# Prompt attention scores of six query tiles in three single-pass products of rounded halves, with the halves made on ScalarE and GpSimd

## The chip, the cores and the metric

The kernel runs on one core of a Trainium2 chip. The metric is the device time of one execution in microseconds, the median of several runs. TensorE multiplies matrices, VectorE, ScalarE and GpSimd work element by element, SyncE (SP) issues the transfers. Each engine has its own queue of instructions and works through it in order; engines wait for each other by semaphores.

## The reference, cut to what matters

One step of a two-layer decoder trunk for a prompt of 1024 tokens and 32 sample tokens. Layer 0 has sparse attention: an indexer picks up to 256 keys for every query, and the queries attend to these alone. In float32:

```python
def sparse_attend(q, k_sel, v_sel, valid):
    B, Q = q.shape[:2]
    qg = q.reshape(B, Q, N_KV_HEADS, N_HEADS // N_KV_HEADS, HEAD_DIM)
    s = jnp.einsum('bqgrd,bqngd->bqgrn', qg, k_sel).astype(jnp.float32) * (HEAD_DIM ** -0.5)
    s = jnp.where(valid[:, :, None, None, :], s, -jnp.inf)
    p = jax.nn.softmax(s, axis=-1).astype(v_sel.dtype)
    o = jnp.einsum('bqgrn,bqngd->bqgrd', p, v_sel)
    return o.reshape(B, Q, N_HEADS * HEAD_DIM)
```

There are 16 query heads and 4 heads of keys and values, of 64 elements each. The kernel computes all scores up to the diagonal and masks those that were not picked, which gives the same sum.

## The kernel before

The prompt's queries are cut in eight tiles of 128; tile i sees L = 128 (i + 1) keys. A **pair** n = 8 i + t is tile i with two of the 16 heads, t being a slab of 128 rows in which two heads lie, 64 rows each (g = 0, 1). There are 64 pairs, in order; pairs 0 to 7 have 128 keys and pairs 56 to 63 have 1024.

For one pair TensorE makes the scores of both heads (`pe_scores`, L1855), VectorE adds the mask and finds the row's extreme (`dve_min`, L1942), ScalarE takes the exponential and its sum (`act_exp`, L1986), VectorE inverts the sum (`dve_inv`, L1949), GpSimd scales the probabilities by it, head 0 and then head 1 (`pool_att`, L2023), TensorE transposes them (`pe_turn`, L1866 for the first four blocks of keys, L1871 for the others), ScalarE and VectorE copy the transposed blocks out (`act_turned` L1993, `dve_turned` L1957), TensorE multiplies by the values (`pe_values`, L1884), and ScalarE and VectorE store the result as a rounded half and the rest (`act_out` L1998 in `hhi`, `dve_out` L1963 in `hlo`).

The order on each engine is written out by hand. With four slots for probabilities, scores run LA = 3 pairs ahead. TensorE's iteration n is turn(n, 0), values(n - 1), turn(n, 1), scores(n + 3) and then, up to pair 25, one or two chunks of a matrix for the second layer's conditioning (`pe_pair_chunks`, L1897), whose weights come in by transfers in the meantime. ScalarE's iteration n is copy(n, 0), exponential(n + 2, 0), out(n - 1), copy(n, 1), exponential(n + 2, 1) and small copies of the chunks. GpSimd's iteration n is the scaling of pair n. VectorE makes the masks of the tiles in the first 28 pairs (`dve_masks_at`), one or two steps in each.

A product of two float32 operands (`F32`) takes several passes through the array; operands rounded to `F32R` take one. The dense products of the kernel (`product`, L595) use this: an operand is split in a rounded half (`hhi`, `uhi`) and the rest (`hlo`, `ulo`), and three single-pass products, high by high, high by low and low by high, are added up. `split_hi` (ScalarE, L580) and `split_lo` (GpSimd, L587) make the halves of the weights, in rings `uhi` and `ulo` of four slots. The attention scores are float32 products: queries from `hhi` as float32 (the last slab from `xn`), keys from `kT`.

The first four weights of the output projection, which follows the attention, are split during it: by ScalarE behind its iterations 49, 52, 55 and 58, by GpSimd behind its iterations 50, 53, 56 and 59.

Of the kernel before, what the change touches and what calls it, by code (L numbers as in the profile page):

```python
# [7 lines left out]
F32 = mybir.dt.float32  # L8
# [3 lines left out]
ACT = mybir.ActivationFunctionType  # L12
ALU = mybir.AluOpType
AX_X = mybir.AxisListType.X

P = 128
D = 1024
KT = D // P
SEQ = 1024
# [5 lines left out]
CH = T // NCH  # L25
# [32 lines left out]
MM0 = {"proj": 0, "out": 54, "ffn0": 54 + 3 * KT}  # L58
# [16 lines left out]
UP_END = {p: 3 * p + 3 for p in range(6)} | {6: 27, 7: 27} | {p: 30 + 3 * (p - 8) for p in range(8, 17)}  # L75
# [275 lines left out]
def program(nc, x_prompt, x_sample, c_prompt, c_sample, cache_k, cache_v, cache_kidx, state_conv, page_table,  # L351
# [6 lines left out]
    q_scr = nc.dram_tensor("q_scratch", [P, KT, T], F32, kind="Internal").ap()  # L358
# [5 lines left out]
    with ExitStack() as ctx:  # L364
# [15 lines left out]
        def layout(*specs):  # L380
            return place(AREA["y"], *specs)

        ident, ones, vc, vec_g, sT, mod, gsc, wraw, uhi, ulo = place(
            0, ("ident", [P, P], F32), ("ones", [P, P], F32), ("vc", [P, 168], F32), ("vec_g", [P, 64], F32),
            ("sT", [P, KT, 2 * NB], F32), ("mod", [P, 96, 9], F32), ("gsc", [P, 4, KT, 9], F32),
            ("wraw", [P, WR, KT, P], F32), ("uhi", [P, WR, KT, P], F32R), ("ulo", [P, WR, KT, P], F32R))
# [92 lines left out]
        PS = ctx.enter_context(nc.psum_tensor("PS", [P, 8, 512], F32))  # L479
        bank = [PS[:, i, :] for i in range(8)]  # L480

        def wide(i):

            return PS[:, i:i + 2, :].rearrange("p b n -> p (b n)")
# [10 lines left out]
        up_hi, up_lo, up_mm = sem("up_hi"), sem("up_lo"), sem("up_mm")  # L495
        yo_upd, yo_tmp = sem("yo_upd"), sem("yo_tmp")
        f_sq, f_st, f_af, f_hi, f_lop, f_lod, f_smp = (sem(f"f_{x}") for x in ("sq", "st", "af", "hi", "lop", "lod", "smp"))
        evac, rot_mm, ts_rdy, pm_rdy, qc_rdy, fin_rdy = (sem(x) for x in (
            "evac", "rot_mm", "ts_rdy", "pm_rdy", "qc_rdy", "fin_rdy"))
# [12 lines left out]
        kx_loaded, kx_mm, kx_rdy, kxn_rdy, sdot_mm, sdot_rdy, ssc_mm, smp_loaded, smp_rdy = (sem(x) for x in (  # L512
            "kx_loaded", "kx_mm", "kx_rdy", "kxn_rdy", "sdot_mm", "sdot_rdy", "ssc_mm", "smp_loaded", "smp_rdy"))
# [9 lines left out]
        s_mm, p_min, p_exp, tpa_mm, tpb_mm, eva, evb, pv_mm, r_inv, o_hi, o_rdy = (  # L523
            sem(x) for x in ("s_mm", "p_min", "p_exp", "tpa_mm", "tpb_mm", "eva", "evb", "pv_mm", "r_inv", "o_hi", "o_rdy"))
        q_loaded = [sem(f"q_loaded{i}") for i in range(2)] + [qs_loaded]
# [46 lines left out]
        def split_hi(act, seg, k, mm_free, per=0, it=None, cols=P):  # L572

            u = UP0[seg] + k
            slot, cnt = raw_count(seg, k, per, it)
            act.wait_ge(w_loaded[slot], cnt)
            if seg == "out":
                act.wait_ge(wq_loaded[slot], 16 * WQ_LOADS[slot] + 48 * out_loads(k))
            after(act, up_mm, mm_free)
            act.activation(uhi[:, u % WR, :, 0:cols], wraw[:, slot, :, 0:cols], ACT.Copy).then_inc(up_hi, 1)  # L580

        def split_lo(pool, seg, k, per=0, it=None, cols=P):

            u = UP0[seg] + k
            slot = raw_count(seg, k)[0]
            after(pool, up_hi, u + 1 if it is None else it * per + u + 1)
            pool.tensor_tensor(ulo[:, u % WR, :, 0:cols], wraw[:, slot, :, 0:cols],  # L587
                               uhi[:, u % WR, :, 0:cols].bitcast(F32), ALU.subtract).then_inc(up_lo, 1)
# [33 lines left out]
        def cols_of(n):  # L622
            return slice(CH * n, CH * n + width(n))
# [736 lines left out]
        L_OF = {i: P * (i + 1) for i in range(8)}  # L1360
        S_AT = {}
        at = 0
# [11 lines left out]
        def q_of(i, t):  # L1374

            at = slice(P * i, P * i + P)
            return xn[:, t, at] if t == KT - 1 else hhi[:, t, at].bitcast(F32)

        def prob(n, g, c=None):

            s = slice(0, L_OF[n // 8]) if c is None else c
            return PbS[:, n % NSLOT, g, s] if n < 32 else Pb[:, n % NSLOT, g, s]
# [6 lines left out]
        def sp_att(sp):  # L1389

            for n in range(NCH):
                sp.wait_ge(up_mm, UP_END[16] - 2 + n)
                sp.wait_ge(q_stored[n], 16 * (KT - 1))
                sp.dma_start(hhi[:, 0:KT - 1, cols_of(n)].bitcast(F32), q_scr[:, 0:KT - 1, cols_of(n)]).then_inc(q_loaded[n], 16)
            sp_chunks(sp, 8 * SG_W, 8 * SG_W + 8)
            sp.wait_ge(fin_rdy, 45)
            sp.dma_start(q_scr[:, KT - 1, SEQ:T], xn[:, KT - 1, SEQ:T]).then_inc(q_stored[2], 16)
            sp_chunks(sp, 8 * SG_W + 8, ADA1)
            for m in range(WR):
                sp_out_w(sp, m)  # L1400
            sp.wait_ge(y_spilled, 16)
            sp.wait_ge(mask_rdy, 7)
            sp.dma_start(y[:, 6:8, :], y_scr[:, 6:8, :]).then_inc(y_back, 16)
            for i in range(4):
                sp.wait_ge(k_stored[i], 48 if i == 0 else 32)
            sp.wait_ge(vs_stored, 16)
            sp.wait_ge(p_min, 2 * NPAIR)
            sp.dma_start(y[:, 4:6, :], y_scr[:, 4:6, :]).then_inc(y_back, 16)
# [81 lines left out]
        def cols(L):  # L1490
            return [slice(c, min(c + 512, L)) for c in range(0, L, 512)]
# [331 lines left out]

        NPAIR = 64
        LA = NSLOT - 1

        def mask_of(i):
            return cneg[:, P - P * i:2 * P] if i < 2 else masks[:, S_AT[i]:S_AT[i] + L_OF[i]]
# [9 lines left out]
        def pe_scores(pe, n):  # L1838

            i, t = divmod(n, 8)  # L1840
            if t == 0:
                pe.wait_ge(q_loaded[(P * i + P - 1) // CH], 16)
                if i == 0:
                    pe.wait_ge(ada_read, G0 + SG_W)
                    pe.wait_ge(ts_rdy, 45)
                    pe.wait_ge(fin_rdy, 43)
                if i == 4:
                    pe.wait_ge(ada_read, G0 + N_SG)
            if n == 2:
                pe.wait_ge(fin_rdy, 45)  # L1850
            after(pe, p_min, 2 * n)
            cs = cols(L_OF[i])
            for j, c in enumerate(cs):
                for g in range(2):
                    last = pe.matmul(wide(2 * g)[:, c], q_of(i, t)[64 * g:64 * g + 64],  # L1855
                                     kT[64 * g:64 * g + 64, t // 4, c], start=True, stop=True)
                    if j == len(cs) - 1:
                        last.then_inc(s_mm, 1)

        def pe_turn(pe, n, g):  # L1860

# [53 lines left out]
        def pe_att(pe):  # L1915
            for n in range(LA):
                pe_scores(pe, n)
# [10 lines left out]
        def dve_min(dve, n):  # L1928

            i = n // 8  # L1930
            for g in range(2):
                dve.wait_ge(s_mm, 2 * n + g + 1)
                if n >= NSLOT:
                    m = n - NSLOT
                    if n == 32 and g == 0:
                        dve.wait_ge(ada_read, G0 + N_SG)
                    if m < 32:
                        dve.wait_ge(tpa_mm, turned(m, g))
                    else:
                        dve.wait_ge(tpb_mm, turned_b(m, g))  # L1940
                at = MX + 2 * (n % NSLOT) + g
                dve.tensor_tensor_reduce(out=prob(n, g), in0=wide(2 * g)[:, 0:L_OF[i]], in1=mask_of(i),  # L1942
                                         scale=1.0, scalar=-NEG, op0=ALU.add, op1=ALU.min, accum_out=bv[:, at:at + 1])\
                    .then_inc(p_min, 1)

# [54 lines left out]
        def act_att(act):  # L2000
            for n in range(LA - 1):
                for g in range(2):
                    act_exp(act, n, g)
            for n in range(NPAIR):
                for g in range(2):
                    act_turned(act, n, g)
                    if n + LA - 1 < NPAIR:
                        act_exp(act, n + LA - 1, g)
                    if n and g == 0:
                        act_out(act, n - 1)  # L2010
                act_pair_chunks(act, n)
                if n in (49, 52, 55, 58):
                    split_hi(act, "out", (n - 49) // 3, MM0["out"])
            act_out(act, NPAIR - 1)

        def pool_att(pool):

            for n in range(NPAIR):
                pool.wait_ge(r_inv, n + 1)
                for g in range(2):  # L2020
                    at = RI + 2 * (n % NSLOT) + g
                    p = prob(n, g)
                    pool.tensor_scalar(p, p, bv[:, at:at + 1], 1.0, ALU.mult, ALU.mult).then_inc(p_nrm, 1)  # L2023
                if n in (50, 53, 56, 59):
                    split_lo(pool, "out", (n - 50) // 3)


        w_out = attn_w_out[0].rearrange("(a g r d) n -> d a g r n", a=2, g=2, r=4)
# [1589 lines left out]
```

## Time and profile before

| | |
|---|---|
| median of 3 runs | 2634.79 us (2630.44 to 2640.76) |
| the profiled execution | 2635.32 us |
| its span | 2633.5 us |
| mean granted clock of TensorE | 0.983 |
| busy share of the span: TensorE | 95% |
| VectorE, GpSimd, ScalarE | 67%, 49%, 42% |
| pairs of the attention | from 383 to 651 us |

Times are microseconds from the start of the span. TensorE's records overlap, so the start of the next record says better than the length when a product was through. An engine's share over the whole span says little here, since the change lies in one stage.

### The profile page before, as it was taken

Reading aid. Unit: us, or ns where it says so; the run is one execution under the profiler, and the core shown is the slowest. Engines: PE = TensorE matmul, PEld = TensorE weight load, DVE = VectorE, ACT = ScalarE, POOL = GpSimd, SP = SyncE. Lnnn points to the kernel's source line nnn. Section 1 sums busy time; section 2 is a strip of 40 time slices with the busy share of each in tenths; the row PEclk is TensorE's granted clock in tenths of the full one; section 3 lists DMA queues with packets and bytes.
Section 4 is the critical chain, followed back from the end, with each engine's and each line's share of the span. In section 5 each row is a group of like instructions: output and inputs, shape, how many; then the busy total and the mean of one; then the engine's idle time right before and its main releaser. Section 6 shows DMA issues by size and latency. Waiting matters only on the chain.

```text
span 2633.5 us, 51699 instructions
## 1 busy us (share of the span) xinstructions
PE 2512.0 (95%) x20164; PEld 2312.3 (88%) x20164; DVE 1771.3 (67%) x3137; ACT 1101.9 (42%) x2061; POOL 1287.4 (49%) x967
## 2 busy tenths in 40 slices
PE   6979999999998999999999989999989999999999
PEld 4848874677798999999999989999989999999999
DVE  6388888665347756656567687767785665656775
ACT  5155656775235444344212343332454444442223
POOL 3404652344134656566544545545455656654454
PEclk7999999999999999999999999999999999999999
DMA  9205557201433435344894333328334534469731
GB/s 322 78 21 153 177 207 255 70 2 68 129 113 101 146 124 164 117 155 139 328 349 167 117 98 106 107 82 328 117 98 131 164 117 155 139 207 366 278 131 70
DMA packets 316390, 408.00 MB, mean 155 GB/s; under 512 B 40816, under 2 KB 227032, under 8 KB 313338
## 3 DMA queue, kind: packets, MB, share of 16 engines
q1 hardware_dynamic: 316154, 404.75, 45.9%
q8 instruction: 161, 2.64, 0.4%
q14 instruction: 75, 0.61, 0.1%
HBM read 284.85 MB, written 119.85 MB: 154 GB/s over the span
## 4 chain that ended last, share of the span: by engine, by line
PE 70%; DVE 11%; DMA 6%; issue 5%; POOL 4%; ACT 2%; SPq 2%; ACTq 0%; DVEq 0%; POOLq 0%
PE PS L595 10%; PE PS L2492 9%; PE PS L2494 9%; PE PS L2493 9%; PE PS L2553 5%; PE PS L2555 5%; PE PS L2556 5%; PE PS L1855 3%; PE PS L1884 2%; PE PS L1866 2%; POOL ring L2864 2%; DMA t_scratch<-stage 2%; DMA a_scratch<-stage 1%; POOL stage L2877 1%; DVE s_all L1552 1%
## 5 line engine op out<-in xcount | busy, mean ns | idle before, releaser
L2492 PE MATMUL PS<-th,ring 128*128 128x264 f32 x2800 | 800.2, 286 | 19.9 <-DVE y L3007 8.2
L2494 PE MATMUL PS<-th,ring 128*128 128x264 f32 x2800 | 796.8, 285 | 0.0
L2493 PE MATMUL PS<-th,ring 128*128 128x264 f32 x2800 | 795.9, 284 | 0.0
L2492 PEld LDWEIGHTS PS<-th,ring 128*128 128x128 f32 x2800 | 527.8, 189 | 26.8 <-issue 26.1
L2493 PEld LDWEIGHTS PS<-th,ring 128*128 128x128 f32 x2800 | 528.0, 189 | 0.0
L2494 PEld LDWEIGHTS PS<-th,ring 128*128 128x128 f32 x2800 | 527.9, 189 | 0.0
L2864 POOL TENSOR_TENSOR ring<-wraw,ring 128x512 fp32r<-128x512 f32 x232 | 340.3, 1469 | 368.1 <-ACT ring L2648 367.8
L2864 POOL TENSOR_TENSOR ring<-sums,ring 128x512 fp32r<-128x512 f32 x216 | 322.2, 1493 | 276.3 <-ACT ring L2648 276.3
L2553 PE MATMUL PS<-th,ring 128*128 128x264 f32 x1232 | 354.8, 288 | 14.3 <-DVE zs L3196 6.7
L2555 PE MATMUL PS<-th,ring 128*128 128x264 f32 x1232 | 352.9, 286 | 0.0
L2556 PE MATMUL PS<-th,ring 128*128 128x264 f32 x1232 | 352.5, 286 | 0.0
L2648 ACT ACTIVATE ring<-wraw 128x512 fp32r<-128x512 f32 x340 | 211.8, 626 | 299.2 <-PE PS L2556 168.2
L3193 DVE SCALAR_TENSOR_TENSOR y<-PS,mod,y 128x528 f32<-128x528 f32 x308 | 235.0, 766 | 141.2 <-PE PS L2556 128.0
L3007 DVE TENSOR_TENSOR y<-y,PS 128x528 f32<-128x528 f32 x150 | 104.9, 699 | 293.8 <-PE PS L2494 293.6
L2648 ACT ACTIVATE ring<-sums 128x512 fp32r<-128x512 f32 x216 | 136.1, 631 | 353.2 <-PE PS L2494 173.3
L2553 PEld LDWEIGHTS PS<-th,ring 128*128 128x128 f32 x1232 | 234.4, 190 | 16.1 <-issue 11.7
L2556 PEld LDWEIGHTS PS<-th,ring 128*128 128x128 f32 x1232 | 234.7, 191 | 0.0
L2555 PEld LDWEIGHTS PS<-th,ring 128*128 128x128 f32 x1232 | 234.6, 190 | 0.0
L2877 POOL TENSOR_TENSOR stage<-y,stage 128x528 fp32r<-128x528 f32 x110 | 179.2, 1629 | 77.3 <-ACT stage L2668 77.3
L595 PE MATMUL PS<-hhi,uhi 128*128 128x352 f32 (+1 forms) x552 | 189.0, 342 | 14.5 <-DVE hlo L1267 7.3
L2696 ACT ACTIVATE y<-PS 128x528 f32<-128x528 f32 x173 | 105.1, 607 | 186.4 <-PE PS L2494 185.3
L595 PE MATMUL PS<-hhi,ulo 128*128 128x352 f32 (+1 forms) x552 | 180.8, 328 | 0.0
(393 smaller groups left out, 5164.4 us busy)
## 6 DMA issues: line engine op xcount, KB each, us to landing
t_scratch<-stage SPq DMA_DIRECT2D x154, 528.0 KB, 3.3
th<-t_scratch SPq DMA_DIRECT2D x77, 1056.0 KB, 8.7
wraw<-in_ffn_w_gu_dram SPq DMA_DIRECT2D x96, 512.0 KB, 5.2
wraw<-in_ada_w_dram SPq DMA_DIRECT2D x80, 512.0 KB, 4.8
wraw<-in_ffn_w_down_dram SPq DMA_DIRECT2D x80, 256.0 KB, 5.9
wraw<-in_conv_w_in_dram SPq DMA_DIRECT2D x28, 512.0 KB, 5.3
y<-y_scratch SPq DMA_DIRECT2D x12, 1056.0 KB, 8.9
y_scratch<-y SPq DMA_DIRECT2D x6, 2112.0 KB, 7.9
```

The lines of the kernel that those rows point to most:

```text
L595: last = pe.matmul(out, w(kt), x(kt), start=(n == 0), stop=(n == 3 * count - 1))
L2492: pe.matmul(out, hi, x[:, TH, k, :], start=(k == 0 and i in (1, 2, 5)), stop=False, skip_group_check=True)
L2493: pe.matmul(out, hi, x[:, TL, k, :], start=False, stop=False, skip_group_check=True)
L2494: last = pe.matmul(out, lo, x[:, TH, k, :], start=False, stop=(k == 3), skip_group_check=True)
L2553: pe.matmul(out, hi, x[:, TH, 2 * k + s, :], start=(k == 0 and i in (1, 2, 5)), stop=False, skip_group_check=True)
L2555: pe.matmul(out, hi, x[:, TL, 2 * k + s, :], start=False, stop=False, skip_group_check=True)
L2556: last = pe.matmul(out, lo, x[:, TH, 2 * k + s, :], start=False, stop=(k == 1), skip_group_check=True)
L2648: act.activation(slot_of(p)[:, RH, :], split_source(p), ACT.Copy).then_inc(w_hi, 1)
L2696: act.activation(out, result(r, it.groups), ACT.Silu if it.kind == "g" and pos == 6 else ACT.Copy).then_inc(rd_a, 1)
L2864: pool.tensor_tensor(w[:, RL, :], split_source(p), w[:, RH, :].bitcast(F32), ALU.subtract).then_inc(w_lop, 1)
L2877: pool.tensor_tensor(lo.rearrange("p (s n) -> p s n", s=2), token_part(v, i), hi.rearrange("p (s n) -> p s n", s=2), ALU.subtract).then_in ...
L3193: ins = dve.scalar_tensor_tensor(out=out, in0=result(r, BOTH), scalar=gate_of(f, m)[:, 0:1], in1=out, op0=ALU.mult, op1=ALU.add)
```

## The change

Three things change.

The scores of tiles 2 to 7 become three single-pass products of halves. Tile 4's 640 keys are cut in two pieces of 320 in place of 512 and 128, and VectorE reads them from two banks. Tiles 0 and 1 keep their float32 products.

The halves have to be made. The queries are now loaded into `hlo`. ScalarE rounds them to `hhi` (in the last slab from `xn` to `hlo`) in halves of four slabs, each at the end of its iteration n, with n = 5, 7, 9, 11, 13, 15, ..., 27; GpSimd subtracts behind its scaling of pair n, with the same n. The keys' halves lie in two slots each of `uhi` and `ulo`: ScalarE rounds them in iterations 0 and 1, GpSimd subtracts in iterations 1 to 4.

Those slots are in use until the last scores, so the output weights are split in iterations 50, 61, 62 and 63, the last three behind a wait for all scores, on both engines with the same n.

```diff
-            return xn[:, t, at] if t == KT - 1 else hhi[:, t, at].bitcast(F32)
+            return xn[:, t, at] if t == KT - 1 else hlo[:, t, at].bitcast(F32)
+
+        SPLIT0 = 2
+        K_AT, KL_AT = {0: 0, 1: 1}, {1: (0, 0), 2: (0, 1), 3: (1, 0), 4: (1, 1)}
+        Q_AT = {5: (2, 0), 7: (2, 1), 9: (3, 0), 11: (3, 1)} | {13 + 2 * x: (4 + x // 2, x % 2) for x in range(8)}
+        q_hi, q_lo, Q0 = kx_mm, kx_rdy, 4
+
+        def q_parts(i, t):
+
+            at = slice(P * i, P * i + P)
+            return (hlo[:, t, at], hhi[:, t, at]) if t == KT - 1 else (hhi[:, t, at], hlo[:, t, at])
+
+        def k_part(w, a):
+            return w[:, 2 + a].rearrange("p k x -> p (k x)")
+
+        def pieces(i):
+            return [slice(0, 320), slice(320, 640)] if i == 4 else cols(L_OF[i])
+
+        def score_of(i, g, j, c):
+
+            return PS[:, 2 * g + j, 0:320] if i == 4 else wide(2 * g)[:, c]
...
+        def act_q_hi(act, n):
+
+            if n in K_AT:
+                a = K_AT[n]
+                act.wait_ge(up_mm, UP_END[14 + a])
+                act.wait_ge(fin_rdy, 21)
+                act.activation(k_part(uhi, a), kT[:, a, 0:SEQ], ACT.Copy).then_inc(q_hi, 1)
+            if n in Q_AT:
+                i, h = Q_AT[n]
+                at = slice(P * i, P * i + P)
+                for m in {P * i // CH, (P * i + P - 1) // CH}:
+                    act.wait_ge(q_loaded[m], 16)
+                act.wait_ge(up_mm, UP_END[16])
+                ts = slice(4, KT - 1) if h else slice(0, 4)
+                ins = act.activation(hhi[:, ts, at], hlo[:, ts, at].bitcast(F32), ACT.Copy)
+                if h:
+                    act.wait_ge(fin_rdy, 45)
+                    ins = act.activation(hlo[:, KT - 1, at], xn[:, KT - 1, at], ACT.Copy)
+                ins.then_inc(q_hi, 1)
+
+        def pool_q_lo(pool, n):
+
+            if n in KL_AT:
+                a, h = KL_AT[n]
+                c = slice(512 * h, 512 * h + 512)
+                pool.wait_ge(q_hi, Q0 + a + 1)
+                pool.tensor_tensor(k_part(ulo, a)[:, c], kT[:, a, c], k_part(uhi, a)[:, c].bitcast(F32), ALU.subtract)\
+                    .then_inc(q_lo, 1)
+            if n in Q_AT:
+                i, h = Q_AT[n]
+                at = slice(P * i, P * i + P)
+                pool.wait_ge(q_hi, Q0 + 2 + 2 * (i - SPLIT0) + h + 1)
+                ts = slice(4, KT - 1) if h else slice(0, 4)
+                ins = pool.tensor_tensor(hlo[:, ts, at], hlo[:, ts, at].bitcast(F32), hhi[:, ts, at].bitcast(F32), ALU.subtract)
+                if h:
+                    ins = pool.tensor_tensor(hhi[:, KT - 1, at], xn[:, KT - 1, at], hlo[:, KT - 1, at].bitcast(F32), ALU.subtract)
+                ins.then_inc(q_lo, 1)
...
-                sp.dma_start(hhi[:, 0:KT - 1, cols_of(n)].bitcast(F32), q_scr[:, 0:KT - 1, cols_of(n)]).then_inc(q_loaded[n], 16)
+                sp.dma_start(hlo[:, 0:KT - 1, cols_of(n)].bitcast(F32), q_scr[:, 0:KT - 1, cols_of(n)]).then_inc(q_loaded[n], 16)
...
+        OUT_AT = (50, 61, 62, 63)
...
             after(pe, p_min, 2 * n)
-            cs = cols(L_OF[i])
+            if i < SPLIT0:
+                for g in range(2):
+                    pe.matmul(wide(2 * g)[:, 0:L_OF[i]], q_of(i, t)[64 * g:64 * g + 64],
+                              kT[64 * g:64 * g + 64, t // 4, 0:L_OF[i]], start=True, stop=True).then_inc(s_mm, 1)
+                return
+            if t % 4 == 0:
+                pe.wait_ge(q_lo, Q0 + 4 + 2 * (i - SPLIT0) + t // 4 + 1)
+            (hi, lo), a = q_parts(i, t), t // 4
+            cs = pieces(i)
             for j, c in enumerate(cs):
-                for g in range(2):
-                    last = pe.matmul(wide(2 * g)[:, c], q_of(i, t)[64 * g:64 * g + 64],
-                                     kT[64 * g:64 * g + 64, t // 4, c], start=True, stop=True)
-                    if j == len(cs) - 1:
-                        last.then_inc(s_mm, 1)
+                for x, (q, w) in enumerate(((hi, uhi), (lo, uhi), (hi, ulo))):
+                    for g in range(2):
+                        last = pe.matmul(score_of(i, g, j, c), q[64 * g:64 * g + 64], k_part(w, a)[64 * g:64 * g + 64, c],
+                                         start=(x == 0), stop=(x == 2))
+                        if j == len(cs) - 1 and x == 2:
+                            last.then_inc(s_mm, 1)
...
                 act_pair_chunks(act, n)
-                if n in (49, 52, 55, 58):
-                    split_hi(act, "out", (n - 49) // 3, MM0["out"])
+                act_q_hi(act, n)
+                if n in OUT_AT:
+                    if n > 60:
+                        act.wait_ge(s_mm, 2 * NPAIR)
+                    split_hi(act, "out", OUT_AT.index(n), MM0["out"])
             act_out(act, NPAIR - 1)
 
         def pool_att(pool):
...
                     pool.tensor_scalar(p, p, bv[:, at:at + 1], 1.0, ALU.mult, ALU.mult).then_inc(p_nrm, 1)
-                if n in (50, 53, 56, 59):
-                    split_lo(pool, "out", (n - 50) // 3)
+                pool_q_lo(pool, n)
+                if n in OUT_AT:
+                    split_lo(pool, "out", OUT_AT.index(n))
```

## Rows read from the trace of the kernel before

**Rows 1.** The chain of waits, 395 to 660 us, shares by line.
```profile
by line: PE PS L1855 24.9%; PE PS L1884 24.2%; PE PS L1866 20.9%; PE PS L1871 5.9%; DMA wraw<-in_ada_w_dram 4.7%; PE PS L1897 4.0%; issue 3.6%; DVE mscr L1699 2.3%; DVE PbS L1942 1.4%; SPq L1421 1.3%; SPq L1420 0.8%; DVE mscr L1697 0.8%; PO
```

**Rows 2.** Timeline of TensorE, pair 27: start, length, engine, line, what, count.
```profile
477.98 0.66 PE L1866 MATMUL PS<-ident,PbS 128*128 128x128 f32 x4
...
479.59 0.66 PE L1866 MATMUL PS<-ident,PbS 128*128 128x128 f32 x4
...
480.18 1.13 PE L1855 MATMUL PS<-kT,hhi 64*128 64x512 f32 x4
...
481.54 0.66 PE L1866 MATMUL PS<-ident,PbS 128*128 128x128 f32 x4
```

**Rows 3.** Timeline of TensorE, the scores of pair 63.
```profile
633.13 1.99 PE L1855 MATMUL PS<-kT,xn 64*128 64x512 f32 x8
```

**Rows 4.** The chain of waits, an output projection's 24 single-pass products.
```profile
679.70 4.02 PE PS L595 x24
```

**Rows 5.** Timelines of ScalarE and GpSimd, pair 27.
```profile
480.78 0.71 ACT L1986 ACTIVATE PbS<-PbS,bv 128x512 f32<-128x512 f32 x1
480.79 1.36 POOL L2023 TENSOR_SCALAR PbS<-PbS,bv 128x512 f32<-128x512 f32 x2 [2.92 <-DVE bv L1949]
```

**Rows 6.** The page's costliest groups: count, busy us, mean ns, idle before.
```profile
L2864 POOL TENSOR_TENSOR ring<-wraw,ring 128x512 fp32r<-128x512 f32 x232 | 340.3, 1469 | 368.1 <-ACT ring L2648 367.8
...
L2648 ACT ACTIVATE ring<-wraw 128x512 fp32r<-128x512 f32 x340 | 211.8, 626 | 299.2 <-PE PS L2556 168.2
```

**Rows 7.** Groups by line and shape, 383 to 655 us.
```profile
L587 POOL TENSOR_TENSOR ulo<-wraw,uhi 128x1024 fp32r<-128x1024 f32 x4 | 9.5, 2374 | 3.8 <-ACT uhi L580 3.8
...
L1119 POOL TENSOR_TENSOR xn<-qcB,pafB 128x352 f32<-128x352 f32 x2 | 1.9, 928 | 0.2
```

**Rows 8.** Timelines of TensorE, ScalarE and GpSimd, pairs 5 and 6.
```profile
403.35 0.33 PE L1866 MATMUL PS<-ident,PbS 128*128 128x128 f32 x1
...
406.00 0.33 PE L1866 MATMUL PS<-ident,PbS 128*128 128x128 f32 x1
...
404.64 0.39 ACT L1986 ACTIVATE PbS<-PbS,bv 128x128 f32<-128x128 f32 x1
...
405.03 0.37 ACT L1911 ACTIVATE qstage<-PS 128x256 f32<-128x256 f32 x1
...
405.53 0.72 POOL L2023 TENSOR_SCALAR PbS<-PbS,bv 128x128 f32<-128x128 f32 x2 [3.14 <-DVE bv L1949]
```

**Rows 9.** Timelines of ScalarE, GpSimd and TensorE, pairs 49 to 51.
```profile
573.65 1.05 ACT L580 ACTIVATE uhi<-wraw 128x1024 fp32r<-128x1024 f32 x1
...
577.84 1.03 ACT L1986 ACTIVATE Pb<-Pb,bv 128x896 f32<-128x896 f32 x1
...
574.78 2.37 POOL L587 TENSOR_TENSOR ulo<-wraw,uhi 128x1024 fp32r<-128x1024 f32 x1 [1.09 <-ACT uhi L580]
577.13 2.00 POOL L2023 TENSOR_SCALAR Pb<-Pb,bv 128x896 f32<-128x896 f32 x2
...
574.06 0.66 PE L1866 MATMUL PS<-ident,Pb 128*128 128x128 f32 x4
...
579.27 0.66 PE L1866 MATMUL PS<-ident,Pb 128*128 128x128 f32 x4
```

**Rows 10.** Timelines of TensorE and ScalarE, pairs 61 to 63.
```profile
635.05 0.66 PE L1866 MATMUL PS<-ident,Pb 128*128 128x128 f32 x4
...
639.47 0.66 PE L1866 MATMUL PS<-ident,Pb 128*128 128x128 f32 x4 [0.41 <-POOL Pb L2023]
...
643.83 0.63 PE L1866 MATMUL PS<-ident,Pb 128*128 128x128 f32 x4 [0.35 <-ACT PT L1993]
...
639.16 1.14 ACT L1986 ACTIVATE Pb<-Pb,bv 128x1024 f32<-128x1024 f32 x1
```

**Rows 11.** Windows of TensorE: stretch, busy, granted clock, DMA share, GB/s.
```profile
384.00:388.00 4.00, 1.37 (x9) 0.80 1.08 371
388.00:392.00 4.00, 3.34 (x23) 0.50 1.02 409
```

More of the change, by code:

```diff
@@ new lines, in k_part, with by_banks @@
+        def k_part(w, a):
[4 more added lines that the diff above has]
+            return PS[:, 2 * g + j, 0:320] if i == 4 else wide(2 * g)[:, c]
+        def by_banks(i, x):
+            return x.rearrange("p (a b) -> p a b", a=2) if i == 4 else x
+        def act_q_hi(act, n):
[16 more added lines that the diff above has]
+                ins.then_inc(q_hi, 1)
@@ L1941, in dve_min @@
                 at = MX + 2 * (n % NSLOT) + g
-                dve.tensor_tensor_reduce(out=prob(n, g), in0=wide(2 * g)[:, 0:L_OF[i]], in1=mask_of(i),
+                dve.tensor_tensor_reduce(out=by_banks(i, prob(n, g)),
+                                         in0=PS[:, 2 * g:2 * g + 2, 0:320] if i == 4 else wide(2 * g)[:, 0:L_OF[i]],
+                                         in1=by_banks(i, mask_of(i)),
                                          scale=1.0, scalar=-NEG, op0=ALU.add, op1=ALU.min, accum_out=bv[:, at:at + 1])\
```

## The prediction

> **What bounds the kernel now.** I read the chain of waits first, then TensorE's timeline pair by pair, then the timelines of ScalarE and GpSimd in the same stretch, then the granted clock. The chain of waits over the attention stretch [rows 1] is TensorE's own: scores (L1855) 24.9%, values (L1884) 24.2%, the transposes of the probabilities (L1866, L1871) 26.8%. The reader is to see that TensorE there waits for almost nobody, so a shorter score is worth its length, as long as nothing new comes between a pair and the next one.
>
> The order of one pair is what matters. TensorE's iteration n is: turn(n,0), values(n-1), turn(n,1), scores(n+3), chunks. In pair 27 [rows 2] the first turn starts at 477.98, the second at 479.59, the scores at 480.18, and the first turn of pair 28 at 481.54: a period of 3.56 us with no idle. GpSimd works a pair ahead: it scales pair 28's probabilities from 480.79, two products in 1.36 us, while TensorE is still in pair 27 [rows 5]. That lead is its slack, and the turn of pair 28 needs the first of the two.
>
> **The saving on TensorE.** The last pair's scores are eight records, four products of 512 columns in two pieces, from 633.13 to the next turn at 635.05, 1.92 us [rows 3, 10]. A pair of 512 keys shows 1.13 us and one of 1024 keys 1.99 us, so 512 keys more cost 0.86 us [rows 2, 3]: four times 512 columns at 2.4 GHz (0.213 us), with the two 64-row halves side by side (one after the other they would need eight times). The change makes three passes of these four. The ideal saving of a pair is one pass, L/2.4 ns: 0.16, 0.21, 0.27, 0.32, 0.37 and 0.43 us in tiles 2 to 7, eight pairs each, 14.1 us. Each pass now loads its own weights. The single-pass products of the projections show what that costs: 24 of 352 columns in 4.02 us [rows 4], 0.168 us for 0.147 us of columns, so 0.02 us a pass. Three passes in the pairs of tiles 2 and 3 and six in those of tiles 4 to 7 take 4.8 us back: 9.3 us. The bounds: 14.1 us if weight loads hide wholly, and a loss of 28 us if 64-row single-pass products do not run side by side (six passes' time for four), which no row shows directly; the four-pass ones do run so, and I take 9.3.
>
> **The moved work.** Keys: ScalarE rounds two blocks of 1024 in pairs 0 and 1, GpSimd subtracts in four pieces of 512 in pairs 1 to 4, where ScalarE did its part a pair earlier. GpSimd's idle before its scalings is about 3 us there (3.14 us before that of pair 6 [rows 8]), so I cost these at nothing; without that cover it would be some 1.3 us each. The load of the queries into the other buffer moves no queue: same waits, same place on SP.
>
> Queries: twelve halves, in pairs 5, 7, 9, 11, 13, 15, 17, 19, 21, 23, 25 and 27. Here ScalarE and GpSimd have the **same** pair number. ScalarE rounds at the end of its iteration n, behind the exponential of pair n+2, which stands behind TensorE's turn(n,1). GpSimd subtracts right behind its scaling of pair n, which it did one pair early, and its queue is in order: it now stands waiting for ScalarE with the scaling of pair n+1 behind it, and turn(n+1,0) waits for that scaling. The lead is gone. The period of such a pair becomes
>
> E (first turn to the end of ScalarE's last exponential, and of a small copy behind it where there is one) + Q (rounding) + S (subtraction) + N (scaling, first half) + three hand-overs of 0.08 us (ScalarE's rounding ends at 574.70, GpSimd starts at 574.78 [rows 9]).
>
> Pieces: Q is 0.63 us for 512 elements [rows 6]; with 1.05 us for 1024 [rows 9] that is 0.20 us plus 0.83 ns an element, so a half that goes in 384 and 128 takes 0.83 us. S from 2.37 us for 1024 and 0.93 us for 352 [rows 7] is 1.27 us for 512 and 1.00 + 0.45 = 1.45 us for 384 and 128; the other bound is 1.47 us for 512 beside a busy VectorE [rows 6]. N is half of 0.72 us (tile 0) [rows 8] to half of 1.36 us (tile 3) [rows 5].
>
> Pair 27: E = 480.78 + 0.71 - 477.98 = 3.51 [rows 2, 5], Q 0.83, S 1.45, N 0.68, hand-overs 0.24: 6.71 us for 3.56, so 3.15 us lost. Pair 5: E = 405.03 + 0.37 - 403.35 = 2.05 [rows 8], 0.63, 1.27, 0.36, 0.24: 4.55 us for 2.65, 1.90 us lost. All twelve in the same way, pair 5 first and pair 27 last [rows 2, 5, 8]: E sums to 32.7, Q to 8.8, S to 16.3, N to 6.5, hand-overs to 2.9, in all 67.2 us; their periods now sum to 42.5. Lost: 24.7 us (0.9 to 1.5 in pairs 7, 9, 11, 13 and 21, whose periods now hold waits of their own; 1.9 to 3.2 in the other seven). The pairs between gain no time from it: TensorE runs without idle in them.
>
> **The output weights** move from pairs 49, 52, 55, 58 (ScalarE) and 50, 53, 56, 59 (GpSimd) to 50, 61, 62, 63 on both. What the pair's distance does shows in [rows 9]: ScalarE rounds at 573.65, GpSimd subtracts from 574.78 behind its scaling of pair 50, is through at 577.15 and scales pair 51 from 577.13 on, all before turn(51,0) at 579.27. That is free now, so taking it away saves nothing. In the new place for pair 50: the exponential ends at 578.87; 1.05 + 0.08 + 2.37 + half of 2.00 + 0.08 bring turn(51,0) to 583.45 instead of 579.27: 4.2 us. Pair 61: the exponential of pair 63 ends at 640.30, and 1.05 + 2.37 + about 1.1 + 0.16 bring turn(62,0) to 645.0 instead of 639.47: 5.5 us [rows 10]. Pair 62 has no exponential: 4.2 us from its first turn to the end of ScalarE's copy (in pair 61 the exponential behind that copy starts 4.1 us after the first turn), and the same 4.7 us make 8.9 us for 4.36: 4.5 us. Pair 63 has no pair behind it; ScalarE's rounding lies under the last values and costs nothing. Sum 14.2 us.
>
> In the pairs that stall, the scores of pair n+3 run inside the stall, so their saving is lost: eight pairs of tiles 2 and 3 and one of tile 6, 1.3 us. Left of the saving: 8.0 us.
>
> **The clock.** TensorE's granted clock is 1.0 through the stretch except at its start. There TensorE was busy 1.37 of 4 us, and the clock fell to 0.5, that is 1.2 GHz, for all of the next 4 us, though TensorE was busy 3.34 of them [rows 11]. The stalls of 4 to 6 us will bring the same, and some of those of 2 to 3 us. A fall of 4 us costs at most 2 us (half its length) where TensorE is the bound, and nothing where it lies in a stall. I take 2 us for each of the three long stalls and a little under 1 us for each of the seven short ones of 1.9 us and more: 12 us, between 0 and 26 (the long ones with a fall twice as long, 2 us at each of the seven). The Trainium skill, page "TensorE: Matmul & The Clock Gate", section "Why this matters for your kernels", advises against idle gaps between bursts of matmuls because the clock then goes back to its lower level; it speaks against this change, and taken strictly it makes the last rival but one.
>
> **Sum** against the profiled execution, 2635.3 us (span 2633.5 and 1.8 around it), 0.5 above the median of the runs shown: + 24.7 + 14.2 - 8.0 + 12 = + 42.9, so 2678 us, 1.6% slower.
>
> **Rivals.**
> Hidden after all (0.06): the splits fit into GpSimd's and ScalarE's idle time, and the 9.3 us stand: 2626 us. For it: GpSimd idles some 3 us before its scalings [rows 5, 8]. Against it: the idle time lies behind the scaling of pair n, and the subtraction is queued just there, waiting for an end of ScalarE's iteration that comes after it. It decides at one point: whether ScalarE's rounding is done when GpSimd comes to it.
> Half hidden (0.07): the stalls are half my size, because TensorE makes up work in the pairs between, and the clock stays: 2635.3 + 19.5 - 9.3 = 2645 us. Against it: pair 27 has no idle to make up from [rows 2].
> No fall of the clock (0.14): 2666 us.
> The clock falls at all stalls (0.10): 2692 us.
> The halves do not run side by side (0.03): instead of 8 us saved some 25 lost outside the stalls, 2711 us.
> My forecast: 0.60.
>
> The range 2650 to 2700 leaves out the first two and the last. Under 0.5% (13 us) counts as no change, which is about what a measurement can tell here: faster 0.06, same 0.07, slower 0.87.
>
> **What would show it.** Right: GpSimd's subtraction begins directly at the end of ScalarE's rounding in all twelve pairs, and the turn of the next pair waits for GpSimd 1 to 3 us; gaps of 4 us and more on TensorE after pairs 50, 61 and 62; scores of the last pairs in about 1.5 us for 1.92. The saving is wrong if these take over 1.9 us; the stall is wrong if GpSimd finds the rounded half ready; the clock is wrong if the attention stretch shows 1.0 throughout or 0.5 for most of it. The prediction as a whole fails if ScalarE runs a pair ahead of GpSimd.

## The result, and the profile after

The changed kernel takes **2690.74 us** (2685.32 to 2695.25, four runs) against 2635.2 us for the kernel before (four runs): ratio **1.0214, interval 1.0197 to 1.0231**. Forecast were 2678 us and 1.6% slower. The profiled execution took 2688.33 us, its span 2686.5 us, 53.0 us more than before; TensorE's mean granted clock fell from 0.983 to 0.973.

Lines have moved: the turns are now L1937 and L1942, the values L1955, the scores of tiles 2 to 7 L1926, the exponential L2059, GpSimd's scaling L2099; ScalarE rounds the queries in L1416 and L1419, GpSimd subtracts in L1435 and L1437. The output weights are still rounded in L580 and subtracted in L587.

The chain of waits of the kernel after, 395 to 660 us as in [rows 1], by line:

```profile
by line: PE PS L1955 24.3%; PE PS L1937 23.6%; PE PS L1926 17.5%; POOL hlo L1435 5.1%; PE PS L1942 4.9%; PE PS L1968 4.8%; POOL PbS L2099 4.0%; ACT PbS L2059 3.2%; issue 3.0%; PE PS L1916 2.0%; ACT hhi L1416 2.0%; POOL ulo L587 0.9%; ACT PT
```

The scores went from 24.9% to 17.5% (and 2.0% for those of tiles 0 and 1). Part of this is the gain, part only that the same 265 us now hold fewer pairs. New in the chain are GpSimd's subtraction L1435, its scaling L2099, ScalarE's exponential and its rounding L1416, together over 14%: TensorE now waits for a relay of the two other engines. Pair 27 shows it, to be set beside [rows 2]; timeline of TensorE of the kernel after (in brackets the idle time of the engine just before, and what ended it):

```profile
511.40 0.66 PE L1937 MATMUL PS<-ident,PbS 128*128 128x128 f32 x4
...
513.60 0.50 PE L1926 MATMUL PS<-uhi,hhi 64*128 64x512 f32 x2
...
517.82 1.12 PE L1937 MATMUL PS<-ident,PbS 128*128 128x128 f32 x4 [2.89 <-POOL PbS L2099]
```

and of ScalarE and GpSimd, beside [rows 5]:

```profile
514.20 0.71 ACT L2059 ACTIVATE PbS<-PbS,bv 128x512 f32<-128x512 f32 x1
...
514.90 0.51 ACT L1416 ACTIVATE hhi<-hlo 128x384 fp32r<-128x384 f32 x1
515.32 0.30 ACT L1419 ACTIVATE hlo<-xn 128x128 fp32r<-128x128 f32 x1
...
515.69 0.99 POOL L1435 TENSOR_TENSOR hlo<-hlo,hhi 128x384 fp32r<-128x384 f32 x1 [5.45 <-ACT hlo L1419]
516.65 0.45 POOL L1437 TENSOR_TENSOR hhi<-xn,hlo 128x128 fp32r<-128x128 f32 x1
517.08 2.69 POOL L2099 TENSOR_SCALAR PbS<-PbS,bv 128x512 f32<-128x512 f32 x4
```

Read it as a relay: the exponential ends at 514.91, the rounding at 515.62, GpSimd, idle for 5.45 us, takes over at 515.69, begins to scale pair 28 at 517.08, and the turn of pair 28 starts at 517.82 after 2.89 us of idle TensorE. Pair 27 takes 6.42 us for 3.56.

It is so in all twelve pairs. What ended GpSimd's idle time ahead of L1435, from the groups by line, 383 to 530 us of the kernel after (us, times):

```profile
  ACT hlo L1419: 37.2, 6
  ACT hhi L1416: 36.1, 6
```

and the waits of TensorE, 401 to 523 us (us in total, times, longest):

```profile
PE PS L1937 <- POOL PbS L2099: 31.7, 12, 3.4
```

Twelve subtractions, twelve times after an idle wait for ScalarE, and twelve waits of TensorE for GpSimd's scaling.

The second thing to see is the pair behind a stall. Windows of the kernel after, one a pair, pairs 18 to 24 (TensorE's, its loads', VectorE's, ScalarE's and GpSimd's busy time, then the granted clock, the DMA share and GB/s):

```profile
459.65:465.76 6.11, 6.11 (x41) 3.57 (x41) 1.89 (x6) 2.44 (x7) 1.62 (x3) 0.52 0.01 3
465.76:471.94 6.18, 3.12 (x37) 1.88 (x33) 4.76 (x12) 2.94 (x9) 2.54 (x4) 1.00 0.74 245
471.94:476.92 4.98, 4.98 (x40) 3.20 (x41) 1.19 (x4) 2.44 (x7) 1.63 (x3) 0.66 0.03 12
476.92:483.60 6.68, 3.31 (x37) 1.90 (x33) 6.23 (x13) 3.13 (x9) 2.85 (x3) 0.93 0.76 235
483.60:490.11 6.51, 6.51 (x42) 3.85 (x43) 1.98 (x6) 2.66 (x7) 1.62 (x3) 0.55 0.01 3
490.11:496.24 6.13, 3.24 (x35) 1.85 (x33) 5.27 (x12) 3.21 (x10) 2.31 (x4) 1.00 0.65 207
496.24:501.67 5.43, 5.43 (x42) 3.48 (x42) 1.19 (x4) 2.87 (x7) 1.94 (x3) 0.69 0.20 56
```

Odd pairs (19, 21, 23) are half idle at a clock near 1.0. Even pairs are busy throughout, and the clock is near 0.5, that is 1.2 GHz, for much of them. The clock falls behind the idle time, in the pair in which TensorE has no idle to hide it: pair 18 takes 6.11 us, before 3.61. The granted clock of before was 1.00 in every pair from 5 to 28; pair 18 of the kernel before:

```profile
444.61:448.22 3.61, 3.61 (x38) 1.98 (x39) 2.83 (x8) 2.34 (x7) 1.65 (x3) 1.00 0.51 162
```

Not every stall brings the fall. Pairs 26 and 28 of the kernel after:

```profile
508.30:511.40 3.10, 3.10 (x30) 2.18 (x31) 0.29 (x1) 2.26 (x6) 1.95 (x3) 1.00 0.69 191
517.82:523.40 5.58, 5.58 (x30) 3.85 (x31) 0.29 (x1) 2.99 (x8) 1.95 (x3) 0.50 0.07 27
```

TensorE idled 2.89 us just ahead of each of them, as it did ahead of pair 24; ahead of pair 12, which ran at 0.68, it idled 1.74 us. So the length of this wait alone does not tell where the clock falls; what does stays open.

The output weights, beside [rows 9, 10]; timelines of GpSimd, TensorE and ScalarE, pairs 50 and 61 to 63 of the kernel after:

```profile
613.77 2.34 POOL L587 TENSOR_TENSOR ulo<-wraw,uhi 128x1024 fp32r<-128x1024 f32 x1 [6.03 <-ACT uhi L580]
...
617.16 1.11 PE L1937 MATMUL PS<-ident,Pb 128*128 128x128 f32 x4 [4.33 <-POOL Pb L2099]
...
682.09 1.11 PE L1937 MATMUL PS<-ident,Pb 128*128 128x128 f32 x4 [5.84 <-POOL Pb L2099]
...
687.53 0.66 PE L1937 MATMUL PS<-ident,Pb 128*128 128x128 f32 x4
...
688.71 1.05 ACT L580 ACTIVATE uhi<-wraw 128x1024 fp32r<-128x1024 f32 x1
...
693.33 1.11 PE L1937 MATMUL PS<-ident,Pb 128*128 128x128 f32 x4 [4.71 <-POOL Pb L2099]
```

Where the 53.0 us went, from first turn to first turn of every pair, after minus before: the twelve pairs with query halves +27.8; the pairs between them (6 to 28, even) +12.8; 29 to 49 -4.8; 50 +4.1; 51 +2.25; 52 to 60 -2.95; 61 +5.4; 62 +6.9; pair 63 up to the first product of the projection behind it +2.0. The rest, -0.5, is the stretch before the first turn (383.41 us, before 387.61; over all the kernels below it lies between 383.4 and 389.8, though that part of them hardly differs), pairs 0 to 4 (2.2 more), and all that lies behind the attention (1.5 more).

### The profile page after: what moved, and what is told of

It is laid out like the page before. It is cut to its first block, busy times and chain, and to the rows that moved or that the text cites. A ratio compares the mean times of both kernels' runs of the same rounds, so it can differ in the third digit from the quotient of the medians.

```text
span 2686.5 us, 52085 instructions
## 1 busy us (share of the span) xinstructions
PE 2523.6 (94%) x20324; PEld 2339.2 (87%) x20324; DVE 1781.2 (66%) x3137; ACT 1112.6 (41%) x2081; POOL 1314.8 (49%) x989
## 4 chain that ended last, share of the span: by engine, by line
PE 68%; DVE 10%; DMA 7%; POOL 6%; issue 4%; ACT 3%; SPq 1%; ACTq 0%; DVEq 0%; POOLq 0%
PE PS L595 9%; PE PS L2569 9%; PE PS L2571 8%; PE PS L2570 8%; PE PS L2630 4%; PE PS L2632 4%; PE PS L2633 4%; PE PS L1955 3%; DMA t_scratch<-stage 3%; PE PS L1937 3%; POOL ring L2941 2%; PE PS L1926 2%; POOL stage L2954 2%; DMA a_scratch<-stage 1%; DVE s_all L1613 1%
```

## The experiments

My theory (**order**): the whole loss comes from GpSimd subtracting in the same pair in which ScalarE rounds, and from the clock that falls behind those stalls; the products themselves save about 9 us. Rivals: the added work is too much for the two engines wherever it stands (**load**); the single-pass products bring nothing or cost time (**product**); the slow pairs behind the stalls come from work that has piled up, not from the clock (**backlog**).

**All subtractions a pair late.** The keys' moved up by one so that they keep their pairs.

```diff
-... KL_AT = ... {1: (0, 0), 2: (0, 1), 3: (1, 0), 4: (1, 1)}
+... KL_AT = ... {0: (0, 0), 1: (0, 1), 2: (1, 0), 3: (1, 1)}
-                pool_q_lo(pool, n)
-                if n in OUT_AT:
-                    split_lo(pool, "out", OUT_AT.index(n))
+                pool_q_lo(pool, n - 1)
+                if n == 51:
+                    split_lo(pool, "out", 0)
+            for k in range(1, 4):
+                split_lo(pool, "out", k)
```

> The changed kernel with every subtraction of GpSimd one pair later (queries behind pairs 6, 8, ..., 28, the first output weight behind 51, the other three behind the last pair), ScalarE's roundings and all products as changed. Order theory (the price of the change is that GpSimd waits, in order, for a rounding that ScalarE makes one iteration later, plus the clock falls that these waits bring): all fifteen stalls and the falls go, and the saving of the products is left: 2625 us, between 2621 and 2630. Load theory (the price is the added rounding and subtracting itself, on ScalarE and GpSimd): the work is the same, so 2690 us. Product theory (the single-pass products are slower in the short tiles): 2680 us or more, since only the output weights' part goes.

Measured: 2624.06 us, ratio **0.9963 (0.9949 to 0.9976)**: the loss is gone and a gain of about 10 us, 0.4%, stands in its place. All fifteen stalls went with one change of order. GpSimd and TensorE in pairs 27 and 28, the relay above with one pair more of lead:

```profile
482.27 1.36 POOL L2099 TENSOR_SCALAR PbS<-PbS,bv 128x512 f32<-128x512 f32 x2 [1.88 <-DVE bv L2022]
484.07 1.00 POOL L1435 TENSOR_TENSOR hlo<-hlo,hhi 128x384 fp32r<-128x384 f32 x1 [0.44 <-ACT hlo L1419]
485.03 0.46 POOL L1437 TENSOR_TENSOR hhi<-xn,hlo 128x128 fp32r<-128x128 f32 x1
485.47 1.37 POOL L2099 TENSOR_SCALAR PbS<-PbS,bv 128x512 f32<-128x512 f32 x2
...
483.15 0.60 PE L1937 MATMUL PS<-ident,PbS 128*128 128x128 f32 x4
...
486.23 0.44 PE L1937 MATMUL PS<-ident,PbS 128*128 128x128 f32 x2
```

and its waits of TensorE, 406 to 486 us:

```profile
PE PS L1937 <- POOL PbS L2099: 3.3, 7, 1.2
```

GpSimd scales pair 28 (482.27) before it subtracts (484.07), so the turn at 483.15 waits for nothing; pair 29 is scaled in time for 486.23. The waits for GpSimd fall from 31.7 us to 3.3. The twelve pairs sum to 41.1 us (before 42.5, after 70.3), the pairs between to 38.8 (38.9, 51.8).

**Only the queries' subtractions late** (the edits of `KL_AT` and of `pool_q_lo` alone).

> Only the subtractions of the queries' and keys' halves one pair later; the output weights as in the change. Order theory: the 27.8 us of the twelve pairs 5 to 27 and the 12.8 us of the pairs between them go, the stalls after pairs 50, 61 and 62 stay: 2650 us, between 2645 and 2656. Load theory and product theory: 2690 us.

Measured: 2645.33 us, ratio 1.0055 (1.0032 to 1.0077). The twelve pairs sum to 42.3 us and the pairs between to 38.5; pairs 50, 51, 61 and 62 take 9.32, 7.51, 9.85 and 11.29 us as in the changed kernel.

**Only the output weights' subtractions late** (the other edits alone).

> Only the output weights' subtractions late (behind pair 51 and behind the last pair); the queries' as in the change. Order theory: the stalls after pairs 50, 61 and 62 (4.1 + 5.4 + 6.9 us), the 2.2 us in pair 51 and some 3 us of slow clock behind pair 63 go: 2669 us, between 2665 and 2675. If the late subtraction of the last three weights holds up the output projection instead, it stays above 2675.

Measured: 2669.88 us, ratio 1.0149 (1.0116 to 1.0182). Now the twelve pairs keep 70.4 us and the pairs between 49.6; pairs 50, 51, 61 and 62 are back at 4.91, 4.95, 4.42 and 4.36. The same subtraction that stood behind a GpSimd idle for 6.03 us (L587, above) here waits 1.08 us and lies under pair 51; timeline of GpSimd:

```profile
613.31 2.39 POOL L587 TENSOR_TENSOR ulo<-wraw,uhi 128x1024 fp32r<-128x1024 f32 x1 [1.08 <-ACT uhi L580]
```

The two parts add up as far as the intervals tell: over the version with both late (0.9963) the one stands 0.0092 higher and the other 0.0186, together 0.0278; the change stands 0.0251 higher.

**The stalls without the saving.** All splits as in the change; the scores of tiles 2 to 7 again float32 products, of the queries' rounded half with the keys, with tile 4's keys again in pieces of 512 and 128. The rest of the queries is left out.

```diff
-                for x, (q, w) in enumerate(((hi, uhi), (lo, uhi), (hi, ulo))):
...
+                    last = pe.matmul(wide(2 * g)[:, c], hi[64 * g:64 * g + 64].bitcast(F32),
+                                     kT[64 * g:64 * g + 64, a, c], start=True, stop=True)
```

> All splits of the change at the same places, but the scores are float32 products again, of the rounded query half and the whole keys (the low half of the queries is left out of the scores). Order theory: the stalls stay and the saving goes, 2690.7 + 8 = 2699 us, between 2694 and 2704. Product theory: the products were what cost, so 2640 to 2660 us. Load theory: as the order theory.

Measured: 2695.46 us, ratio 1.0242 (1.0219 to 1.0264), about 7 us (0.0028) over the changed kernel, though the two intervals overlap; the sums by pairs say it better: pairs 29 to 49 and 52 to 60 take 139.9 us, as before, for 132.1 in the changed kernel. With the old products the stall of pair 27 is the same; TensorE's timeline, the float32 scores and the next turn:

```profile
516.71 1.13 PE L1925 MATMUL PS<-kT,hhi 64*128 64x512 f32 x4
...
520.94 0.90 PE L1936 MATMUL PS<-ident,PbS 128*128 128x128 f32 x4 [2.73 <-POOL PbS L2096]
```

So the products are not what slows the kernel, and the 7.8 us that they save in these pairs are near the 8.0 us that the prediction left of the saving.

**The kernel before with nothing added**, only the output weights' subtractions in the pair of the rounding:

```diff
-                if n in (50, 53, 56, 59):
-                    split_lo(pool, "out", (n - 50) // 3)
+                if n in (49, 52, 55, 58):
+                    split_lo(pool, "out", (n - 49) // 3)
```

> The kernel before with one edit: GpSimd subtracts the four output weights behind pairs 49, 52, 55 and 58, the same pairs as ScalarE's rounding, in place of one pair later. No work is added. Order theory: four stalls of 4.2 to 4.4 us each, 17 us, and clock falls of 1 to 2.3 us each as after pairs 50 and 61: 2656 us, between 2652 and 2662. Load theory and product theory: no change, 2635 us.

Measured: 2656.8 us, ratio **1.0083 (1.0064 to 1.0103)**. Not one instruction more, 22 us lost: 5.5 us a stall. Timeline of TensorE and GpSimd, pairs 49 and 50, beside [rows 9]:

```profile
579.15 0.96 PE L1866 MATMUL PS<-ident,Pb 128*128 128x128 f32 x4 [4.04 <-POOL Pb L2023]
...
580.67 2.75 PE L1884 MATMUL PS<-PT,v_tok 128*64 128x128 f32 x28
...
586.89 1.75 PE L1884 MATMUL PS<-PT,v_tok 128*64 128x128 f32 x28
...
575.76 2.34 POOL L587 TENSOR_TENSOR ulo<-wraw,uhi 128x1024 fp32r<-128x1024 f32 x1 [6.07 <-ACT uhi L580]
```

The subtraction is as long as before (2.34 us for 2.37), but a pair earlier in GpSimd's queue it holds up the scaling. Pairs 49, 52, 55 and 58 take 9.3 to 9.9 us for 5.2 to 5.9. The same 28 value products take 2.75 us right behind the stall and 1.75 us a pair later: the clock again (0.75 over pair 50, 1.00 over pair 51), and pairs 50, 53, 56 and 59 are 1.6 to 2.9 us longer. Load falls with this run and the first.

**Filling the stalls.** The changed kernel, with products that nobody reads put in front of the waiting turns, so that TensorE idles less while it waits as long.

```diff
+        FILL = {n: 4 if n < 14 else 6 for n in Q_AT} | {50: 10, 61: 12, 62: 9}
...
+                if n in FILL:
+                    pe.wait_ge(o_rdy, n - 1)
+                for _ in range(FILL.get(n, 0)):
+                    pe.matmul(bank[6 + n % 2][:, 256:512], ident[:], kT[:, 0, 0:256], start=True, stop=True)
```

> The change with idle TensorE time filled: in the iterations that stall, 4 to 12 products of 128 columns by 256 that nobody reads follow the scores, 1.7 to 5.2 us of them. The stalls themselves stay. Clock theory (the loss in the pairs between the stalling ones, 12.8 us, in pair 51 and behind pair 62 comes from the granted clock, which falls because TensorE idles): the clock stays at 1.0 in the stretch and 17 to 22 us come back: 2670 us, between 2664 and 2677. Backlog theory (those pairs are slow because VectorE, ScalarE or the transfers are behind after a stall): no gain or a loss, 2690 to 2700 us.

Measured: 2672.61 us, ratio 1.0151 (1.0121 to 1.018), 0.0063 or 17 us under the changed kernel, with more work on TensorE. Timeline of TensorE around pair 62:

```profile
662.28 5.34 PE L2001 MATMUL PS<-kT,ident 128*128 128x256 f32 x24
668.30 0.66 PE L1938 MATMUL PS<-ident,Pb 128*128 128x128 f32 x4 [0.67 <-POOL Pb L2104]
...
671.22 0.66 PE L1938 MATMUL PS<-ident,Pb 128*128 128x128 f32 x4
```

and the windows of pairs 18 and 51 (columns as above):

```profile
459.06:462.55 3.49, 3.49 (x40) 2.15 (x40) 1.19 (x4) 2.34 (x7) 1.63 (x3) 1.00 0.01 5
...
605.87:610.80 4.93, 4.93 (x55) 4.02 (x54) 1.48 (x4) 3.51 (x7) 2.92 (x3) 1.00 0.01 3
```

The stalls are all still there: the twelve pairs sum to 71.8 us (after 70.3; pair 5 alone is 2.3 us longer, at a clock of 0.57, where the fall at the start of the stretch reached into it), pair 61 takes 9.87. But pair 18 takes 3.49 us at a clock of 1.00 (after 6.11 at 0.52), pair 51 4.93 (7.46), pair 62 8.74 (11.24), and the pairs between sum to 37.8 us (51.8), less than in the kernel before (38.9). Work piled up by the stalls would still be there; so the clock took this time, and backlog falls.

**The late splits without the saving.** The first experiment with the float32 products of the fourth; the rest of the queries is left out of the scores.

> All the splits are made, with GpSimd a pair behind ScalarE, and the scores of tiles 2 to 7 are again float32 products (of the queries' rounded half and the keys; the rest of the queries is left out, so the scores are a little off). Order theory: splits that GpSimd makes a pair late cost nothing, and all of the gain of the late version comes from the products: within 4 us of before, about 10 us over the late version, periods of the twelve split pairs as before (42.5 us in sum). Load theory (the added work itself costs, and the products save more than the sum of the late version shows): 5 us or more over before. If the late version gained by something other than the products, it would stay 5 us or more under before.

Measured: 2635.06 us, ratio **1.0001 (0.9985 to 1.0017)**. The splits cost nothing that these runs can tell when they come a pair late, and the late version's gain is the products': its pairs 5 to 63 sum to 238.0 us, here to 247.6. Product falls.

## Why the prediction was right, and where it was too small

The order of cause held step by step; one term was mis-sized by two thirds, **the clock (12 us, measured 20.0)**, and one by an eighth.

- **The twelve stalls, 24.7 us: measured 27.8.** Pair 27 was put at 6.71 us and took 6.42, pair 5 at 4.55 and took 4.76. E of pair 27 is 3.51 us as worked out (511.40 to 514.91); rounding 0.72 for 0.83, subtraction 1.39 to the start of the scaling for 1.45. The seven pairs put at 1.9 to 3.2 lost 2.1 to 3.0. Of the five put at 0.9 to 1.5, pairs 9, 13 and 21 lost 1.9, 2.25 and 2.3. The piece that was short is N, the first scaling behind the subtraction, put at 6.5 us in the sum. In six of the twelve pairs (5, 9, 13, 17, 21, 25) it began while VectorE was in one step of a mask, L1762, and took 0.81 to 1.55 us; all other scalings of tiles 0 to 3 in the kernel after, but the very first, kept to 0.37 to 0.69 us, by their size. Over their usual lengths these six make 4.0 us, more than the 3.1 us that the sum was short. In pair 21 the first of the two took 1.55 of the 2.11 us (timelines of GpSimd and VectorE, kernel after):

```profile
481.99 2.11 POOL L2099 TENSOR_SCALAR PbS<-PbS,bv 128x384 f32<-128x384 f32 x2
...
481.77 1.32 DVE L1762 SCALAR_TENSOR_TENSOR mscr<-mscr,bv 128x1024 f32<-128x1024 f32 x1
```

  In the first experiment two of this size took 1.14 us, and no scaling was stretched. The prediction took N from pairs without such a neighbour. That the one engine holds up the other is what the rows suggest; no run tested it.
- **The output weights, 14.2 us: measured 13.9** without the clock: 4.1 in pair 50 (4.2), 5.4 in pair 61 (5.5), and 4.4 in pair 62 (4.5; 8.74 us in the filled kernel for 4.36).
- **The saving, 8.0 us: measured 8.2**, as the sum of the pairs that gained (29 to 49, 51 and 52 to 60, pair 51 and those between by the first experiment). With nothing hidden the sum of pairs 5 to 63 in the first experiment is 10.0 us under before and 9.6 under the last run, which has the same splits and the old products; 9.3 were forecast. The overhead of a pass was put at 0.02 us; the steps of the second to the last record below are 0.23 us for 0.213 us of columns. The 64-row single-pass products do run side by side. Timeline of TensorE, a pair of 1024 keys in the kernel after, beside [rows 3]: 1.59 us to the next turn, for 1.92.

```profile
654.08 0.50 PE L1926 MATMUL PS<-uhi,hhi 64*128 64x512 f32 x2
654.42 0.40 PE L1926 MATMUL PS<-uhi,hlo 64*128 64x512 f32 x2
...
655.35 0.39 PE L1926 MATMUL PS<-ulo,hhi 64*128 64x512 f32 x2
655.67 0.66 PE L1937 MATMUL PS<-ident,Pb 128*128 128x128 f32 x4
```

- **The clock, 12 us: measured 20.0.** Behind the twelve stalls 13.0 us, the pairs between against the first experiment (51.75 less 38.77); the forecast had a little under 1 us at seven stalls. Behind the long ones 2.5 in pair 51 (7.46 less 4.95), 2.5 in pair 62 (11.24 less 8.74) and 2.0 in pair 63; the forecast had 2 each. Two steps failed. The first is the length of a fall, on which "A fall of 4 us costs at most 2 us" stands. It was read from the fall at the start of the stretch, in two windows of 4 us [rows 11], and these end before the fall does. The next window of the same trace (TensorE, columns as there) is at the lower level too, though TensorE was busy for all of it:

```profile
392.00:396.00 4.00, 4.00 (x31) 0.50 0.85 334
```

  So that fall held for some 8 us, and in the kernel after the clock was 0.52 over the 6.11 us of pair 18. Behind seven short stalls a fall cost 1.0 to 2.6 us (pairs 12, 16, 18, 20, 22, 24 and 28, against the first experiment), 13.1 us in all, where 6 were put. Nor were they all the stalls that had been picked: pairs 11 and 21, put at nothing, brought one, pair 5 a small one (0.6 us) and pair 25 none. The second is "nothing where it lies in a stall", which does not hold in pair 62: its second turn, at 687.53, comes 5.44 us behind the first (2.92 in the filled kernel), and ScalarE's rounding and all that follows it wait for that turn. Behind pairs 7, 9, 13 and 25 the clock stayed at 1.00 and the next pair was no longer than before. The Trainium skill, page "TensorE: Matmul & The Clock Gate", section "Why this matters for your kernels", warns of idle gaps between bursts; the rows of pairs 18 to 24 and of the filled kernel agree. The prediction's strict reading of it, a fall at every stall, did not come true: pairs 8, 10, 14 and 26 ran at 1.00.
- **The rivals.** "Hidden after all" falls with GpSimd's idle time before every one of the twelve subtractions, "half hidden" with the 27.8 us and with the pairs between, which made up nothing and grew. "No fall of the clock" falls with the windows. The time, 2690.7, is nearest to the rival in which the clock falls at all stalls (2692), but by the sizes it isn't that rival: the clock cost 20.0 us, not 26, pairs behind only seven of the twelve stalls grew by 1 us or more, and 3 us are the stalls' own. The 64-row halves do run side by side.
- **The keys and the moved load, nothing: right.** The run with the late splits and the old products is at 1.0001. Pairs 0 to 4 took 2.2 us more in the changed kernel, but not for the keys: with the keys' splits in the same pairs they took 15.3 us in the second experiment (before 15.7), and the granted clock was back at 1.00 by pair 2 there, and only by pair 5 in the changed kernel.

The terms with their measured sizes, 27.8 + 13.9 - 8.2 + 20.0 - 0.5 for the rest, make the 53.0 us between the two spans.

## What to carry to other kernels

When one engine hands work to another whose queue is in order, look not at whether the second engine has idle time but at whether the first is through when the second comes to that place in its queue; half-finished work that no one needs soon belongs one iteration behind. Here that was worth 2.5% of the whole kernel with no instruction more or less. Price a stall of TensorE with the pair behind it: about a third of the loss here was the clock's, most of it in pairs that waited for nobody, and it shows only in the granted clock. Made a pair late, this change is the faster kernel, by a little: 0.9963 (0.9949 to 0.9976) of the time before.

## What the runs showed of the hardware that was not expected

- The granted clock was 0.52 to 0.69 over whole pairs in which TensorE was busy from end to end (18, 20, 22 and 24), each behind a pair in which it had idled about half the time; with products that nobody reads in that idle time it was 1.00 in pair 18, and the kernel was 17 us faster for doing more. Behind pairs 7, 9, 13 and 25 of the changed kernel, which stalled too, the clock stayed at 1.00; 2.89 us of idle time ahead of pair 26 brought no fall, and as much ahead of pair 28 did (0.50).
- GpSimd's scaling was stretched where it began inside VectorE's mask step L1762: 1.55 us for a usual 0.58 in pair 21, with the mask step at 1.32 us. In the first experiment GpSimd began the subtraction of pair 21 just before that mask step, and there the mask step was stretched to 2.24 us, the subtraction not (1.28 us, 1.26 in the kernel after); timelines of GpSimd and VectorE:

```profile
461.88 1.28 POOL L1435 TENSOR_TENSOR hlo<-hlo,hhi 128x512 fp32r<-128x512 f32 x1
...
462.00 2.24 DVE L1762 SCALAR_TENSOR_TENSOR mscr<-mscr,bv 128x1024 f32<-128x1024 f32 x1
```

  In both, the one that began second was the longer one. No run varied this on its own.
